# The first gate and up tiles accumulated side by side, two contraction blocks at a time

## The chip, the cores and the metric

The kernel runs as one program on the 8 cores of one Trainium2 chip, two dies of four cores. Every core executes the same instructions on its own data. The metric is the device time of one execution in microseconds, taken on the slowest of the eight cores.

Names of the engines: TensorE (PE in the rows; PEld is its weight load) multiplies matrices, VectorE (DVE) and ScalarE (ACT) work element by element, GpSimd (POOL) does small side jobs, SyncE (SP) issues the DMA transfers. They run beside each other and meet only at semaphores.

## The reference

A two-layer hybrid transformer over 512 tokens plus 16 meta tokens, width 1024. Each layer is a half-weighted SwiGLU block, an attention block, and another half-weighted SwiGLU block; only the start of the first one matters here:

```
def rms_norm(x, g, eps=EPS):
    xf = x.astype(jnp.float32)
    y = xf * lax.rsqrt(jnp.mean(xf * xf, axis=-1, keepdims=True) + eps)
    return (y * g.astype(jnp.float32)).astype(x.dtype)

def swiglu(x, w_gate, w_up, w_down):
    return (jax.nn.silu(x @ w_gate) * (x @ w_up)) @ w_down
...
    for l in range(DEPTH):
        h = h + 0.5 * swiglu(rms_norm(h, ffn1_norm[l]), ffn1_w_gate[l], ffn1_w_up[l], ffn1_w_down[l])
        hn = rms_norm(h, mix_norm[l])
        ...
        h = h + 0.5 * swiglu(rms_norm(h, ffn2_norm[l]), ffn2_w_gate[l], ffn2_w_up[l], ffn2_w_down[l])
```

## The kernel before, in words

Data lie transposed: features on the 128 partitions, tokens along the free axis. The width of 1024 is 8 contraction blocks (`KD`) of 128. A product in full float32 precision is made of three faster ones: each operand is split in a high and a low part (`w_hi`, `w_lo`; `xg[:, d, 0]`, `xg[:, d, 1]`), and a block of the contraction is high by high, high by low, low by high. With 528 tokens (`T`) in two PSUM banks of 264 columns, one block is six matmuls (`all_tokens`, line 558).

ScalarE makes a high part (line 996 for weights, 1006 for tokens), VectorE the low part from it (lines 1278 and 1288). Weights come in units; unit `u` goes through a raw slot (DMA, `load(u)`), then `split_hi(u)`, then `split_lo(u)`, and TensorE waits for `lo_ready`. The class `Splits` sets where in an engine's program a split stands: `splits.upto(v)` splits all units up to `v + 4`, so `upto(-4)` is unit 0, `upto(-3)` unit 1, `upto(-2)` unit 2 and `upto(-1)` unit 3.

The first stage is a gate/up stage: its tiles are gate and up in turn (unit 0 is the first gate tile, unit 1 the first up tile, unit 2 the second gate tile, and so on). Each tile is 8 blocks, accumulated in one of two pairs of PSUM banks; a pair is free again when VectorE has copied the tile out (`tile_out`, awaited by `tile_free`). The normalization is applied after the product, so TensorE can begin before the mean square of the tokens is known. That mean square is made in this way, for the first stage alone: ScalarE squares the eight blocks of `h` (`first_squares`, line 1232, semaphore `squared`), VectorE adds them pairwise to one (`first_pair`, lines 1329, 1346, 1347, semaphore `summed`), TensorE sums its columns with twelve matmuls of one column (`column_sums`, line 576, called by `stats`, which waits for `summed`), VectorE scales the sums (line 1310), GpSimd takes the power (line 1790), and TensorE spreads the result over the partitions (line 586). `STATS_AT[False] = (2, 4)` puts the column sums behind the fifth block of the third tile, `SPREAD_AT` puts the spread behind its eighth.

Nothing schedules the instructions: each engine's program is written out by hand in its own function (`pe`, `act`, `dve`, `pool`, `sp`), each engine runs its list strictly in order, and an instruction whose semaphore is late holds all that stands behind it. SyncE's list begins with unit 0, the parameters, the tokens `h` in four quarters of two blocks each (semaphores `h_in[0..3]`), units 1, 2 and 3 with the constants between, the masks, and the tables.

Of the kernel before, what the change touches and what calls it, by code (L numbers as in the profile page):

```python
# [27 lines left out]
KD = D // P  # L28
# [34 lines left out]
W_SLOTS = 4  # L63
# [210 lines left out]
def build(nc, x_t, w_gu, w_dn, w_ab, w_uq, w_ukv, w_abo, w_skv, w_sq, w_swo, w_gu3, w_dn3, params, row, consts,  # L274
# [12 lines left out]
    with ctx:  # L287
# [111 lines left out]
        g_buf, u_buf, s_buf, p_buf = rows  # L399
# [32 lines left out]
        tiles_ps = [ctx.enter_context(nc.psum_tensor(f"tile{i}", [P, 2, 512], F32)) for i in range(2)]  # L432
# [11 lines left out]
        hi_ready, lo_ready = sem("hi_ready"), sem("lo_ready")  # L444
        used = sem("used")
        tile_out = sem("tile_out")
        aux_full, aux_out = sem("aux_full"), sem("aux_out")
        xg_hi_ready, xg_lo_ready = sem("xg_hi_ready"), sem("xg_lo_ready")
# [19 lines left out]
        def wide(ps):  # L468

            return ps[:, :, 0:HALF_T]  # L470

        def as_wide(r):
            return r[:, 0:T].rearrange("p (c n) -> p c n", c=2)

        def banks(t):

            return tiles_ps[t.pair][:, t.bank, :] if t.near else tiles_ps[t.pair]
# [18 lines left out]
        @block.sync  # L496
        def _(sp):
            def load(u):
                un = units[u]
                if un["before"] is not None:  # L500

                    sp.wait_ge(lo_ready, un["before"] + 1)
                elif un["slot"] >= RAW_A + RAW_MORE:
                    late_free(un["slot"] - RAW_A - RAW_MORE)
                elif u >= RAW_A:

                    sp.wait_ge(o_lo, DH)
                    sp.wait_ge(m_lo, MH)
                src, raw, _, _ = shaped(u)
                sp.dma_start(raw, src).then_inc(landed[un["slot"]], 16)  # L510

            def late_free(i):

                k_tile, v_tile, _ = swa.tiles
                if i < 3:

                    sp.wait_ge(used, v_tile.last_unit + 1)
                elif i < 5:

                    sp.wait_ge(xg_lo_ready, KD * 2)  # L520
                elif i < 6:

                    sp.wait_ge(placed, proj.placed)
                elif i < 9:

                    sp.wait_ge(used, k_tile.units[0])
                else:

                    sp.wait_ge(lo_ready, k_tile.units[0])

            load(0)
            sp.dma_start(par[:, :], params).then_inc(params_in, 16)
            for part in range(4):
                ks = slice(part * KD // 4, (part + 1) * KD // 4)
                sp.dma_start(h[:, ks, :], x_t[:, ks, :]).then_inc(h_in[part], 16)
            load(1)
            load(2)
            sp.dma_start(con[:, :], consts).then_inc(consts_in, 16)
            load(3)
            sp.dma_start(m_ab[:, :], mask_ab).then_inc(masks_in, 16)  # L540
            sp.dma_start(m_swa[:, :], mask_swa).then_inc(masks_in, 16)
            sp.dma_start(lambdas[:, :], row.partition_broadcast(P)).then_inc(lambdas_in, 16)
            sp.dma_start(tab[:, :, :], tables).then_inc(tables_in, 16)
            for u in range(RAW_A, len(units)):
                load(u)
            sp.wait_ge(final_ready, 1)
            sp.dma_start(out, final).then_inc(stored, 16)
            sp.wait_ge(stored, 16)

        @block.tensor  # L550
        def _(pe):
# [52 lines left out]
            def gate_up(st):  # L604
                x = xg_near if st.near else xg
                tokens = near_tokens if st.near else all_tokens
                for n, t in enumerate(st.tiles):
                    u = t.units[0]
                    if not (st.near and n == 1):
                        pe.wait_ge(lo_ready, u + 1)  # L610
                        tile_free(t)
                    for k in range(KD):
# [14 lines left out]
                        mm = tokens(banks(t), u, k, x[:, k, :, :], k == 0, k == KD - 1)  # L627
# [361 lines left out]
        def _(act):  # L989
# [234 lines left out]
            splits.upto(-W_SLOTS)  # L1224
            act.wait_ge(params_in, 16)
            for d in range(KD):
                act.wait_ge(h_in[d // 2], 16)
                residual_hi(0, d, False)
            for d in range(KD):
                if d == 2:  # L1230
                    splits.upto(1 - W_SLOTS)
                act.activation(first_squares[d][:, :], h[:, d, :], ACT.Square).then_inc(squared, 1)
            splits.upto(-1)
            for st in stages:
# [25 lines left out]
        def _(dve):  # L1260
# [21 lines left out]
            def full(t):  # L1282
                dve.wait_ge(used, t.last_unit + 1)
# [42 lines left out]
            def first_pair(st):  # L1326
# [3 lines left out]
                                                  first_squares[j][:, :], ALU.add))  # L1330

                g, u = st.tiles[0:2]
                splits.upto(g.last_unit + 1 - W_SLOTS)
                full(g)
                dve.tensor_copy(as_wide(g_buf), wide(tiles_ps[g.pair])).then_inc(tile_out, 1)
                for i in (0, 2):
# [1 line left out]
                    read = add(i, i + 1)  # L1338
                dve.wait_ge(vec_step, read)
                add(0, 2)  # L1340
                splits.upto(g.last_unit + 2 - W_SLOTS)
                for i in (4, 6):
                    dve.wait_ge(squared, i + 2)
                    read = add(i, i + 1)
# [1 line left out]
                step(dve.tensor_tensor(first_squares[4][:, :], first_squares[4][:, :], first_squares[6][:, :], ALU.add))  # L1346
                dve.tensor_tensor(first_squares[0][:, :], first_squares[0][:, :], first_squares[4][:, :], ALU.add
                                  ).then_inc(summed, KD)
                full(u)
                dve.tensor_copy(as_wide(u_buf), wide(tiles_ps[u.pair])).then_inc(tile_out, 1)  # L1350
                splits.upto(g.last_unit + 3 - W_SLOTS)
                stats(st)
                dve.wait_ge(tile_out, u.o + 1)
                dve.tensor_tensor(g_buf[:, :], g_buf[:, :], rbc[:, :], ALU.mult).then_inc(first_scaled, 1)
# [375 lines left out]
            splits.upto(-W_SLOTS)  # L1730
            dve.wait_ge(params_in, 16)
            for d in range(KD):
                dve.wait_ge(h_in[d // 2], 16)
                residual_lo(0, d, False)
            for st in stages:
# [247 lines left out]
```

## Time and profile before

| | us |
|---|---|
| median of 3 runs | 1091.58 |
| lowest and highest | 1091.34, 1094.36 |
| span of the profiled execution, slowest core (core 4) | 1088.5 |
| spans of the eight cores | 1084.5 to 1088.5 |
| TensorE busy, core 4 | 1036.1 (95% of the span) |

The span runs from the first to the last instruction of a core. The profile gives no device time of its own for the profiled execution beside the span; the median of the timed runs is 3.1 us above the span, and that is what lies around it. The timed run and the profiled one are different executions. Times inside the trace are counted from the span's start, in us. In the rows `start us, us` stand first, then engine, line, operation, `out<-in`, the shape and the number of instructions merged in the row; in brackets stands how long the engine was idle before it and what ended the idle time. The end of a merged row is its start plus its length.

### The profile page before, as it was taken

The numbers are of one execution on the slowest core, as the hardware profiler recorded it, in microseconds if no ns is written. First come the engines' busy times: TensorE is split into PE (matmuls) and PEld (weight loads), VectorE is DVE, ScalarE is ACT, GpSimd is POOL, SyncE is SP. The second block draws the span as 40 slices with busy tenths as digits, with TensorE's granted clock in tenths as the row PEclk, the third lists the DMA queues.
The fourth block names the chain that finished last, engine by engine and source line by source line (L and its number), as shares of the span: only waits on it lengthen the run. The fifth ranks groups of instructions, "written<-read, shape, count | busy, mean of one in ns | idle before, by whom it ended". The sixth has DMA issues, their size and how long they took to land.

```text
span 1088.5 us, 18451 instructions; the slowest of 8 cores (1084.5 to 1088.5 us)
## 1 busy us (share of the span) xinstructions
PE 1036.1 (95%) x7470; PEld 988.9 (91%) x7470; DVE 701.0 (64%) x977; ACT 503.0 (46%) x843; POOL 218.6 (20%) x203
## 2 busy tenths in 40 slices
PE   5999999999999999998899999999999999868996
PEld 5999999999999999998577899999999999748973
DVE  5544542244444545657655899977698877767995
ACT  5422331232232223213544666665566665647993
POOL 0000000000001330000011354442344442101980
PEclk9999999999999999999999999999999999988999
DMA  9533433233243213213001977885577875599994
GB/s 251 153 97 91 121 100 78 62 95 97 86 126 100 78 59 97 79 30 97 20 22 57 279 242 216 253 270 173 167 232 222 261 262 164 163 300 267 281 294 146
DMA packets 66291, 168.36 MB, mean 155 GB/s; under 512 B 5152, under 2 KB 31776, under 8 KB 66080
## 3 DMA queue, kind: packets, MB, share of 16 engines
q1 hardware_dynamic: 66208, 167.20, 51.2%
q8 instruction: 59, 0.97, 0.4%
q14 instruction: 24, 0.20, 0.1%
HBM read 166.92 MB, written 0.26 MB: 154 GB/s over the span
## 4 chain that ended last, share of the span: by engine, by line
PE 81%; DVE 9%; issue 5%; DMA 2%; ACT 1%; POOL 1%; SPq 0%; POOLq 0%; DVEq 0%; ACTq 0%
PE tile L558 41%; PE tile L566 21%; PE tile L568 10%; DVE w_lo L1278 5%; PE aux L771 1%; PE tile L930 1%; DMA h<-x_t 1%; DMA raw<-w_gu 1%; PE aux L576 1%; PE tile L739 1%; PE aux L586 1%; PE aux L759 1%; ACT w_hi L996 1%; DVE neg_max L1525 0%; PE aux L690 0%
## 5 line engine op out<-in xcount | busy, mean ns | idle before, releaser
L996 ACT ACTIVATE w_hi<-raw 128x1024 fp32r<-128x1024 f32 (+2 forms) x173 | 183.3, 1062 | 357.1 <-PE tile L558 324.2
L558 PE MATMUL tile<-xg,w_hi 128*128 128x264 f32 x1760 | 289.6, 287 | 11.6 <-DVE xg L1288 10.8
L558 PEld LDWEIGHTS tile<-xg,w_hi 128*128 128x128 f32 x1760 | 245.8, 191 | 12.2 <-issue 11.5
L1278 DVE TENSOR_TENSOR w_lo<-raw,w_hi 128x1024 fp32r<-128x1024 f32 (+2 forms) x173 | 220.2, 1274 | 50.7 <-ACT w_hi L996 47.6
L566 PE MATMUL tile<-xg_near,w_hi 128*128 128x416 f32 x720 | 217.1, 367 | 2.6 <-DVE xg_near L1288 2.6
L568 PE MATMUL tile<-xg_near,w_lo 128*128 128x208 f32 x720 | 186.3, 259 | 0.0
L558 PE MATMUL tile<-xg,w_lo 128*128 128x264 f32 x880 | 178.4, 285 | 0.0
L1278 DVE TENSOR_TENSOR w_lo<-raw_more,w_hi 128x1024 fp32r<-128x1024 f32 (+1 forms) x90 | 125.5, 1400 | 21.6 <-ACT w_hi L996 19.3
L566 PEld LDWEIGHTS tile<-xg_near,w_hi 128*128 128x128 f32 x720 | 135.0, 188 | 3.7 <-DVE xg_near L1288 3.1
L568 PEld LDWEIGHTS tile<-xg_near,w_lo 128*128 128x128 f32 x720 | 137.6, 191 | 0.0
L558 PEld LDWEIGHTS tile<-xg,w_lo 128*128 128x128 f32 x880 | 136.7, 190 | 0.0
L996 ACT ACTIVATE w_hi<-raw_more 128x1024 fp32r<-128x1024 f32 (+1 forms) x90 | 100.4, 1117 | 35.6 <-PE tile L568 28.9
L558 PE MATMUL tile<-act_all,w_hi 128*128 128x264 f32 x704 | 113.9, 284 | 0.0
L566 PE MATMUL tile<-act_near,w_hi 128*128 128x416 f32 x352 | 105.7, 367 | 0.0
L558 PEld LDWEIGHTS tile<-act_all,w_hi 128*128 128x128 f32 x704 | 97.0, 188 | 0.0
L568 PE MATMUL tile<-act_near,w_lo 128*128 128x208 f32 x352 | 91.1, 259 | 0.0
L1808 POOL TENSOR_TENSOR act_near<-pn,act_near 128x208 fp32r<-128x208 f32 x44 | 62.1, 1412 | 75.8 <-ACT act_near L1017 75.8
L1772 POOL COPY square_sum<-square 128x208 f32<-128x208 f32 (+1 forms) x4 | 5.2, 1288 | 339.8 <-DVE square L1424 313.3
L558 PE MATMUL tile<-act_all,w_lo 128*128 128x264 f32 x352 | 70.8, 283 | 0.0
L568 PEld LDWEIGHTS tile<-act_near,w_lo 128*128 128x128 f32 x352 | 67.2, 191 | 0.0
L1774 POOL TENSOR_TENSOR square_sum<-square_sum,square 128x208 f32<-128x208 f32 (+1 forms) x28 | 41.8, 1494 | 125.6 <-ACT square L1057 86.4
L566 PEld LDWEIGHTS tile<-act_near,w_hi 128*128 128x128 f32 x352 | 66.0, 187 | 0.3
(261 smaller groups left out, 1457.6 us busy)
## 6 DMA issues: line engine op xcount, KB each, us to landing
raw<-w_gu SPq DMA_DIRECT2D x92, 512.0 KB, 4.3
raw_more<-w_gu SPq DMA_DIRECT2D x62, 512.0 KB, 4.8
raw<-w_dn SPq DMA_DIRECT2D x31, 704.0 KB, 5.1
raw_more<-w_dn SPq DMA_DIRECT2D x17, 704.0 KB, 5.9
raw<-w_ab SPq DMA_DIRECT2D x17, 512.0 KB, 3.8
raw<-w_abo SPq DMA_DIRECT2D x8, 512.0 KB, 4.2
w_tails<-w_gu SPq DMA_DIRECT2D x7, 512.0 KB, 7.9
raw_late<-w_gu SPq DMA_DIRECT2D x6, 512.0 KB, 11.3
```

The lines of the kernel that those rows point to most:

```text
L558: mm = pe.matmul(pair[:, bank, 0:HALF_T], wt, x[:, part, bank * HALF_T:(bank + 1) * HALF_T], start=start and n == 0, stop=stop and n == 2)
L566: pe.matmul(ps[:, 0:2 * NEAR].rearrange("p (c n) -> p c n", c=2), wh, x[:, :, 0:NEAR], start=start, stop=False)
L568: return pe.matmul(ps[:, 0:NEAR], wl, x[:, 0, 0:NEAR], start=False, stop=stop)
L576: mm = pe.matmul(aux_ps[a % 2][0:width, 0, j:j + 1], r[:, t0:t0 + width], ones[:, 0:1], start=i == 0, stop=i == len(rows_in) - 1)
L586: mm = pe.matmul(aux_ps[a % 2][:, bank, col:col + width], rstd[0:width, j:j + 1].to_broadcast([width, P]), ident[0:width, 0:width], start= ...
L739: pe.matmul(cols, dq[hd][c][:, q0:q0 + nq], dk[hd][:, ks], start=True, stop=True)
L759: mm = pe.transpose(turn_ps[0:n, bank, col * P:col * P + nq], e_buf[it["m"] % 2][0][0:nq, t0:t0 + n], ident[0:nq, 0:nq])
L771: mm = pe.matmul(value_ps, v[0:n, j, vs], pt[hd % 2][0:n, j, :], start=j == 0, stop=j == len(KEY_TILES) - 1)
L996: act.activation(hi, raw, ACT.Copy).then_inc(hi_ready, 1)
L1278: dve.tensor_tensor(lo, raw, hi, ALU.subtract).then_inc(lo_ready, 1)
L1774: pool.tensor_tensor(square_sum[:, 0:n], square_sum[:, 0:n], square[:, 0:n], ALU.add).then_inc(summed, 1)
L1808: pool.tensor_tensor(act_near[:, i, 1, :], pn[:, :], act_near[:, i, 0, :], ALU.subtract).then_inc(act_lo_ready, 1)
```

## The change

SyncE loads unit 1 between the first and the second quarter of `h`, no longer behind the fourth. TensorE takes the first two tiles together: two blocks of the gate tile, the same two blocks of the up tile, then the next two, four times over; it waits for unit 1 once, ahead of the up tile's first block. The splits move with it on ScalarE and VectorE: unit 1 between the first and second quarter of the tokens, unit 2 two squares into the squares on ScalarE and ahead of the gate tile's copy on VectorE. On VectorE the copy of the up tile and the split of unit 3 now stand ahead of the second half of the additions of squares; they stood behind them. The number of instructions stays the same on every engine.

```
             for part in range(4):
                 ks = slice(part * KD // 4, (part + 1) * KD // 4)
                 sp.dma_start(h[:, ks, :], x_t[:, ks, :]).then_inc(h_in[part], 16)
-            load(1)
+                if part == 0:
+                    load(1)
             load(2)
...
+                first = st.norm == 0 and st.stats
+                if first:
+
+                    g, up = st.tiles[0:2]
+                    for k0 in range(0, KD, 2):
+                        for t in (g, up):
+                            if k0 == 0:
+                                pe.wait_ge(lo_ready, t.units[0] + 1)
+                            for k in (k0, k0 + 1):
+                                if t is g:
+                                    pe.wait_ge(xg_lo_ready, k + 1)
+                                mm = all_tokens(banks(t), t.units[0], k, x[:, k, :, :], k == 0, k == KD - 1)
+                            if k0 == KD - 2:
+                                mm.then_inc(used, 1)
                 for n, t in enumerate(st.tiles):
+                    if first and n < 2:
+                        continue
...
             for d in range(KD):
+                if d == 2:
+                    splits.upto(1 - W_SLOTS)
                 act.wait_ge(h_in[d // 2], 16)
                 residual_hi(0, d, False)
             for d in range(KD):
                 if d == 2:
-                    splits.upto(1 - W_SLOTS)
+                    splits.upto(2 - W_SLOTS)
                 act.activation(first_squares[d][:, :], h[:, d, :], ACT.Square).then_inc(squared, 1)
...
                 g, u = st.tiles[0:2]
-                splits.upto(g.last_unit + 1 - W_SLOTS)
+                splits.upto(g.last_unit + 2 - W_SLOTS)
                 full(g)
                 dve.tensor_copy(as_wide(g_buf), wide(tiles_ps[g.pair])).then_inc(tile_out, 1)
...
                 add(0, 2)
-                splits.upto(g.last_unit + 2 - W_SLOTS)
+                full(u)
+                dve.tensor_copy(as_wide(u_buf), wide(tiles_ps[u.pair])).then_inc(tile_out, 1)
+                splits.upto(g.last_unit + 3 - W_SLOTS)
                 for i in (4, 6):
...
                 dve.tensor_tensor(first_squares[0][:, :], first_squares[0][:, :], first_squares[4][:, :], ALU.add
                                   ).then_inc(summed, KD)
-                full(u)
-                dve.tensor_copy(as_wide(u_buf), wide(tiles_ps[u.pair])).then_inc(tile_out, 1)
-                splits.upto(g.last_unit + 3 - W_SLOTS)
                 stats(st)
```

VectorE's program around the gate tile's copy to the scaling of the column sums, before (w_lo_124 is unit 2's low part, w_lo_125 unit 3's, row_143 and row_144 take the gate and the up tile):

```order
L1278 TENSOR_TENSOR w_lo_123<-raw_114,w_hi_119 128x1024 [waits hi_ready]
L1335 COPY row_143<-tile 128x528 [waits used]
L1329 TENSOR_TENSOR first_square_71<-first_square_71,first_square_72 128x528 [waits squared]
L1329 TENSOR_TENSOR first_square_73<-first_square_73,first_square_74 128x528 [waits squared]
L1329 TENSOR_TENSOR first_square_71<-first_square_71,first_square_73 128x528 [waits vec_step]
L1278 TENSOR_TENSOR w_lo_124<-raw_115,w_hi_120 128x1024 [waits hi_ready]
L1329 TENSOR_TENSOR first_square_75<-first_square_75,first_square_76 128x528 [waits squared]
L1329 TENSOR_TENSOR first_square_77<-first_square_77,first_square_78 128x528 [waits squared]
L1346 TENSOR_TENSOR first_square_75<-first_square_75,first_square_77 128x528 [waits vec_step]
L1347 TENSOR_TENSOR first_square_71<-first_square_71,first_square_75 128x528 [waits vec_step]
L1350 COPY row_144<-tile 128x528 [waits used]
L1278 TENSOR_TENSOR w_lo_125<-raw_116,w_hi_121 128x1024 [waits hi_ready]
```

The same place of VectorE's program, after (the code is 19 lines longer up to here, so line 1354 is the old 1335, 1348 the old 1329, 1368 the old 1347):

```order
L1297 TENSOR_TENSOR w_lo_124<-raw_115,w_hi_120 128x1024 [waits hi_ready]
L1354 COPY row_143<-tile 128x528 [waits used]
L1348 TENSOR_TENSOR first_square_71<-first_square_71,first_square_72 128x528 [waits squared]
L1348 TENSOR_TENSOR first_square_73<-first_square_73,first_square_74 128x528 [waits squared]
L1348 TENSOR_TENSOR first_square_71<-first_square_71,first_square_73 128x528 [waits vec_step]
L1361 COPY row_144<-tile 128x528 [waits used]
L1297 TENSOR_TENSOR w_lo_125<-raw_116,w_hi_121 128x1024 [waits hi_ready]
L1348 TENSOR_TENSOR first_square_75<-first_square_75,first_square_76 128x528 [waits squared]
L1348 TENSOR_TENSOR first_square_77<-first_square_77,first_square_78 128x528 [waits squared]
L1367 TENSOR_TENSOR first_square_75<-first_square_75,first_square_77 128x528 [waits vec_step]
L1368 TENSOR_TENSOR first_square_71<-first_square_71,first_square_75 128x528 [waits vec_step]
```

The up tile's copy and unit 3's split moved from behind the last addition to ahead of the last four; unit 2's split moved from between the additions to ahead of the gate tile's copy.

SyncE's queue at its start (raw_114 is unit 1's slot, h the quarters of the tokens):

```order
 L535 DMA h<-x_t 128x1056
 L510 DMA raw_114<-w_gu 128x1024
+L535 DMA h<-x_t 128x1056 x3
 L510 DMA raw_115<-w_gu 128x1024
```

Unit 1 passed three of the four quarters; the load of unit 2 and all behind it have the same transfers ahead of them as before.

## Rows read from the trace of the kernel before

**Rows 1.** The page: the engines' busy time on the slowest core.

```profile
PE 1036.1 (95%) x7470; PEld 988.9 (91%) x7470; DVE 701.0 (64%) x977; ACT 503.0 (46%) x843; POOL 218.6 (20%) x203
```

**Rows 2.** TensorE's waits on core 4, 0 to 400 us: total, times, longest.

```profile
PE tile L558 <- DVE xg L1288: 10.8, 1, 10.8
...
PE tile L558 <- DVE w_lo L1278: 0.2, 1, 0.2
```

**Rows 3.** Timeline of core 4, TensorE, from the first tile to the column sums.

```profile
12.26 1.08 PE L558 MATMUL tile<-xg,w_hi 128*128 128x264 f32 x4
...
13.58 1.08 PE L558 MATMUL tile<-xg,w_hi 128*128 128x264 f32 x4
...
17.94 0.65 PE L558 MATMUL tile<-xg,w_hi 128*128 128x264 f32 x4
...
18.99 0.76 PE L558 MATMUL tile<-xg,w_hi 128*128 128x264 f32 x4 [0.17 <-DVE w_lo L1278]
...
24.89 0.65 PE L558 MATMUL tile<-xg,w_hi 128*128 128x264 f32 x4
...
28.51 1.39 PE L576 MATMUL aux<-con,first_square 128*128 128x1 f32 x12
29.77 0.73 PE L558 MATMUL tile<-xg,w_hi 128*128 128x264 f32 x4
```

**Rows 4.** Timeline of core 4, ScalarE: high parts of the tokens and of unit 1.

```profile
9.02 1.36 ACT L1006 ACTIVATE xg<-h,par 128x528 fp32r<-128x528 f32 x2 [3.78 <-DMA h<-x_t]
...
10.81 1.36 ACT L1006 ACTIVATE xg<-h,par 128x528 fp32r<-128x528 f32 x2 [0.43 <-DMA h<-x_t]
...
13.05 2.62 ACT L1006 ACTIVATE xg<-h,par 128x528 fp32r<-128x528 f32 x4 [0.88 <-DMA h<-x_t]
...
16.64 1.05 ACT L996 ACTIVATE w_hi<-raw 128x1024 fp32r<-128x1024 f32 x1
```

**Rows 5.** Timeline of core 4, VectorE, the place that the order shows.

```profile
18.86 0.71 DVE L1335 COPY row<-tile 128x528 f32<-128x528 f32 x1
19.49 2.06 DVE L1329 TENSOR_TENSOR first_square<-first_square,first_square 128x528 f32<-128x528 f32 x3
21.86 1.23 DVE L1278 TENSOR_TENSOR w_lo<-raw,w_hi 128x1024 fp32r<-128x1024 f32 x1 [0.32 <-ACT w_hi L996]
23.00 1.32 DVE L1329 TENSOR_TENSOR first_square<-first_square,first_square 128x528 f32<-128x528 f32 x2
...
25.17 0.71 DVE L1347 TENSOR_TENSOR first_square<-first_square,first_square 128x528 f32<-128x528 f32 x1
25.80 0.70 DVE L1350 COPY row<-tile 128x528 f32<-128x528 f32 x1
26.41 1.22 DVE L1278 TENSOR_TENSOR w_lo<-raw,w_hi 128x1024 fp32r<-128x1024 f32 x1
```

**Rows 6.** Spans of cores 2 and 4; gate tile's copy and column sums on core 2.

```profile
core 2: 1088.2 us, clock 0.984
...
core 4: 1088.5 us, clock 0.987
...
19.84 0.71 DVE L1335 COPY row<-tile 128x528 f32<-128x528 f32 x1 [0.73 <-PE tile L558]
...
29.05 1.39 PE L576 MATMUL aux<-con,first_square 128*128 128x1 f32 x12
```

**Rows 7.** Timeline of core 4, TensorE, the third stage's longer column sums.

```profile
421.54 2.73 PE L576 MATMUL aux<-con,row 128*128 128x1 f32 x24
424.14 0.73 PE L558 MATMUL tile<-xg,w_hi 128*128 128x264 f32 x4
...
428.66 0.65 PE L558 MATMUL tile<-xg,w_hi 128*128 128x264 f32 x4
```

**Rows 8.** 424 to 428 us, core 4, then 6: PE busy, granted clock, DMA, GB/s.

```profile
424.00:428.00 4.00, 4.00 (x23) 0.60 0.07 29
...
424.00:428.00 4.00, 4.00 (x36) 1.00 0.02 6
```

More of the change, by code:

```diff
@@ L1732, in _ @@
             for d in range(KD):
+                if d == 2:
+                    splits.upto(1 - W_SLOTS)
                 dve.wait_ge(h_in[d // 2], 16)
```

## The prediction

> **What bounds the kernel now.** I read the busy shares first, then TensorE's waits over the first 400 us, then the timelines of TensorE, ScalarE and VectorE over the first 40 us, then the granted clock wherever TensorE had little to do. TensorE is busy 95% of the span [rows 1]. On core 4 its first matmul waits until 10.8 us for the first token block, and after that it waits 0.2 us for the up tile's weights [rows 2]. So the time is TensorE's work plus its few waits, and a stall put into the first tiles is paid in full, since all later work, the weight loads included, is released by TensorE's progress.
>
> The stretch the change touches: six matmuls (one block) take 1.32 us at first (12.26 to 13.58) and (28.51 - 24.89) / 5 = 0.724 us later [rows 3]. That factor of 1.8 is TensorE's lower clock level (1.2 GHz) against the upper (2.4 GHz). The gate tile's last block starts at 17.94 and ends near 18.66; the up tile starts at 18.99. The five first blocks of the third tile end at 28.51, where the column sums begin with no wait [rows 3]. VectorE ended its last addition of squares at 25.17 + 0.71 = 25.88 [rows 5]. So the sums have 28.51 - 25.88 = 2.6 us of slack. This slack is what I expect to be used up.
>
> **The token quarters and unit 1.** ScalarE takes the first quarter at 9.02, the second at 10.81, the third at 13.05, the fourth behind it with no wait [rows 4]: spacings of 1.8 to 2.2 us. TensorE starts 1.8 us behind the first quarter, and two blocks at 1.32 us keep it busy for 2.6 us. It is behind the data from the first block on and waits for no later quarter [rows 2]. What the side-by-side order is able to save here is only the gap between the tiles, 18.99 - 18.66 = 0.33 us, with 0.12 us of slower restart 0.45 us on core 4. On core 2 there is no such gap: VectorE had waited for the gate tile there, and was ready for it [rows 6].
>
> Unit 1 now lands where the second quarter did (512 KB for 528 KB), so near 10.8. High part 1.05 us [rows 4], low part 1.23 us [rows 5], ready near 13.1; TensorE wants it at 10.80 + 2.64 = 13.44. No wait on core 4; were the spacing 0.3 us longer, the wait would be 0.1 us or so. Bounds for this step: 0 to 0.2 us. The later quarters each land one place later, the second at 13.05: its first block is ready at 13.05 + 0.7 + 0.8 = 14.6, TensorE wants it at 10.80 + 4 x 1.32 = 16.1. The fourth is wanted only behind twelve blocks. No wait. Unit 2 has the same transfers ahead of it and is split on VectorE near 21, ahead of the gate tile's end. The work of the first two tiles then ends at 18.66 + 8 x 0.724 = 24.45 on core 4.
>
> The Trainium skill (DMA: Bandwidth & Descriptors, section on queues, rings and completion order) says that each DMA engine consumes its ring in order while completions of different transfers may overtake each other. By the order of the ring unit 1 takes the second quarter's place, which is what I assume; if it were overtaken the wait for it would be longer, up to a quarter's spacing. No run here shows which.
>
> **The additions of squares: the step that costs.** Each instruction is priced start to start [rows 5]: the copy of a tile 19.49 - 18.86 = 0.63, three additions 2.06, the up tile's copy 26.41 - 25.80 = 0.61, a weight split 23.00 - 21.86 = 1.14, the last four additions 25.88 - 23.00 = 2.88 us.
>
> Before, the chain began with the gate tile's copy at 18.86, behind eight blocks. Now the gate tile is complete only behind fourteen. On core 4 that is 24.45 - 2 x 0.724 = 23.00, and the copy starts 0.2 us later as before (18.86 - 18.66), at 23.20. Then 0.63 + 2.06 + 0.61 + 1.14 + 2.88 = 7.32 us: last addition done at 30.52. The up tile (done at 24.45) and the squares on ScalarE (done before 24) do not lengthen it. TensorE reaches the column sums at 24.45 + 5 x 0.724 = 28.07 and waits until 30.57: a new stall of 2.5 us. The column sums start 30.57 - 28.51 = 2.1 us later than before.
>
> On core 2 the copy started at 19.84 [rows 6]; six blocks later is 24.18, plus 7.32 is 31.50, plus 0.05; the column sums started at 29.05 and now start at 31.55, 2.5 us later. The two slowest cores were 4 and 2, at 1088.5 and 1088.2 [rows 6]; they become 1090.6 and 1090.7. The slowest core gets +2.2 us. Behind the wait in TensorE's list stand three blocks, the spread and all else; VectorE's further chain starts from the column sums and shifts by the same amount. I see nothing that gives this back. Bounds: 1.8 (VectorE's additions 5% quicker) to 2.7 us.
>
> **The clock behind the stall.** The third stage has 24 column sums in a row, 424.14 - 421.54 = 2.6 us of matmuls one column wide. On core 4 the four blocks behind them take 428.66 - 424.14 = 4.52 us, where 4 x 0.724 = 2.90 would do, 1.6 us more [rows 7], and the granted clock in 424 to 428 is 0.60; core 6 had the same sums and kept 1.00 [rows 8]. Of the eight cores five read 0.57 to 0.76 in this stretch and three 1.00. The twelve sums of the first stage (28.51 to 29.77, 1.3 us) are followed by a block at the upper level [rows 3]. Now 2.5 us without a matmul stand directly ahead of these 1.3 us: 3.8 us of little work, longer than the 2.6 us that made five cores of eight fall. I expect a fall to the lower level on most cores, which costs up to 1.6 us each, and 0.8 us where it comes early and part of it passes in the stall. On the slowest core I take 1.6. Bounds: 0 to 1.7 us.
>
> The Trainium skill (TensorE: Matmul & The Clock Gate, section on the HAM clock gate) says that the half rate is the default and activity releases it. By rows 3 and 7 that agrees: half pace behind the first wait and behind the thin matmuls. The same page, in its section on HAM oscillation, lays the fall to waits between runs of matmuls. By such waits alone, with the column sums counted as work, the clock might hold through a wait of 2.5 us; the sum would be +2.2 us, which is the first rival below.
>
> **Sum.** The profiled execution's 1088.5 us of span and 3.1 us around it make the median, 1091.6. Added: 2.2 (stall, less the gap closed) + 1.6 (clock) = 3.8 us. Predicted 1095.4 us, +0.35%.
>
> **The rivals.**
> - The stall comes, the clock holds: +2.2, 1093.8 us. For it: three of eight cores held in rows 8. Against it: the low stretch is 1.2 us longer than theirs.
> - Not slower: in executions without the profiler the quarters land further apart than in the trace. The place is the first tile, the price is the last quarter's lateness. Before, the up tile's eight blocks (5.8 us) all stand behind the last quarter; now only four blocks (2.9 us) do. It begins to count once the spacing is over 2.6 us, and to outweigh the stall and the clock it needs the last quarter some 4 us later than the 14.3 or so that rows 4 imply. Then 1091.0 us. Against it: the spacing is 1.8 to 2.2 us, the same queue on all cores.
> - The delay is made up later, in part: TensorE's later waits are for VectorE or ScalarE, and each would have to shrink. 1092.4 us. Against it: those engines are released by TensorE's own tiles.
> - Two accumulators in turn keep the clock low: if the first twelve blocks beyond the ramp ran at 1.32 us in place of 0.724, ten of them lie ahead of the gate tile's end: 10 x 0.6 = 6.0 us, with the stall 8.2, 1099.8 us. The Trainium skill tells of a kernel whose clock oscillated as it cycled through PSUM banks (TensorE: Matmul & The Clock Gate, section on a second HAM failure mode). Against it: the present blocks change bank at each matmul and run at 0.724.
>
> **Chances.** Stall and clock 0.52 (own range 1094.2 to 1096.4); stall alone 0.22; not slower 0.14; made up in part 0.08; low clock throughout 0.04. Less than 0.3% (3.3 us) can't be told from no change in this kernel. Slower by more: 0.40 of the first case, 0.04 of the second, all 0.04 of the last, 0.48. Within 0.3%: 0.12 of the first, 0.18 of the second, 0.05 of the third, 0.08 of the fourth, 0.43. Faster: 0.09 of the third. The range 1091.6 to 1096.9 leaves out the last case, two thirds of the third and the edge of the first.
>
> **What would show it.** In the changed profile: TensorE waits 2.0 to 2.7 us ahead of the column sums, released by VectorE's last addition (new line 1368); the copy of the gate tile starts near 23.2, 4.3 us later than before; no wait between the first two tiles, and unit 1's low part ready before the first pair of blocks ends; granted clock near 0.6 in the 3 to 4 us behind the sums on most cores. The prediction is wrong if TensorE finds the sums ready, or if it waits for a token quarter, or if later waits shrink by what the stall adds.

## The result: 0.48% slower, and the profile after

| | before | changed |
|---|---|---|
| median of the timed runs, us | 1092.01 | 1097.41 |
| lowest, highest | 1091.34, 1094.36 | 1096.97, 1098.66 |
| ratio, 95% interval | | 1.0048 [1.0033, 1.0063] |
| ratio in a second comparison, on another chip | | 1.0046 [1.0031, 1.0061] |
| spans of the cores in the profile | 1084.5 to 1088.5 | 1089.3 to 1094.8 |

The change costs 5.4 us, and 5.0 in the second comparison; 3.8 us was forecast, and the time lies above the forecast's range, which ended at 1096.9 us. In the changed kernel's code the products are line 559, the column sums 577, the spread 587, VectorE's last addition of squares 1368 and the gate tile's copy 1354.

Spans and mean granted clocks of three cores of the changed kernel, the two slowest among them:

```profile
core 2: 1092.1 us, clock 0.985
...
core 4: 1093.9 us, clock 0.984
core 5: 1094.8 us, clock 0.986
```

TensorE's waits over the first 100 us, core 5 (total, times, longest):

```profile
PE tile L559 <- DVE xg L1307: 12.1, 1, 12.1
PE aux L577 <- DVE first_square L1368: 2.3, 1, 2.3
PE tile L559 <- DVE row L1395: 0.6, 1, 0.6
```

The second line is new against [rows 2]; the 0.2 us for the up tile's weights is gone. TensorE waits for no later quarter of the tokens. The wait at the sums is the same on all eight cores: 2.34 or 2.35 us on each.

Core 4 of the changed kernel, timeline of ScalarE, VectorE and TensorE, answering [rows 3 to 5] (start, length, and in brackets the idle time and what ended it):

```profile
11.13 1.22 PE L559 MATMUL tile<-xg,w_hi 128*128 128x264 f32 x4 [11.13 <-DVE xg L1307]
11.15 1.06 ACT L1013 ACTIVATE w_hi<-raw 128x1024 fp32r<-128x1024 f32 x1 [0.44 <-DMA raw<-w_gu]
...
12.45 1.36 ACT L1023 ACTIVATE xg<-h,par 128x528 fp32r<-128x528 f32 x2 [0.24 <-DMA h<-x_t]
...
24.17 0.71 DVE L1354 COPY row<-tile 128x528 f32<-128x528 f32 x1 [3.81 <-PE tile L559]
24.80 2.06 DVE L1348 TENSOR_TENSOR first_square<-first_square,first_square 128x528 f32<-128x528 f32 x3
26.77 0.70 DVE L1361 COPY row<-tile 128x528 f32<-128x528 f32 x1
27.39 1.21 DVE L1297 TENSOR_TENSOR w_lo<-raw,w_hi 128x1024 fp32r<-128x1024 f32 x1
28.52 1.32 DVE L1348 TENSOR_TENSOR first_square<-first_square,first_square 128x528 f32<-128x528 f32 x2
...
30.69 0.71 DVE L1368 TENSOR_TENSOR first_square<-first_square,first_square 128x528 f32<-128x528 f32 x1
31.54 1.47 PE L577 MATMUL aux<-con,first_square 128*128 128x1 f32 x12 [2.35 <-DVE first_square L1368]
...
36.06 2.16 PE L587 MATMUL aux<-con,rstd 128*128 128x128 f32 x12
38.26 0.71 DVE L1335 COPY rbc<-aux 128x528 f32<-128x528 f32 x1 [5.04 <-PE aux L587]
...
44.60 0.61 PE L559 MATMUL tile<-xg,w_hi 128*128 128x264 f32 x3 [0.56 <-DVE row L1395]
```

VectorE idles for 3.81 us ahead of the gate tile's copy, though ScalarE ends the last square at 22.30 us, and then has ten instructions in a row (24.17 to 31.40, 7.2 us) while TensorE runs dry. From the column sums to the copy of the spread 38.26 - 31.54 = 6.7 us pass. In the kernel before the sums started at 28.51 [rows 3] and the copy of the spread on core 4 stood here:

```profile
33.59 0.71 DVE L1316 COPY rbc<-aux 128x528 f32<-128x528 f32 x1 [3.48 <-PE aux L586]
```

That was 5.1 us. The 1.6 us between the two are the clock. On all eight cores it is down in the stretch behind the sums (the third column from the right is the granted clock; the lowest and the highest of the eight readings):

```profile
core 0: us, PE busy (x), PEclk, DMA share, GB/s
33.00:37.00 4.00, 4.00 (x23) 0.57 0.00 0
...
core 7: us, PE busy (x), PEclk, DMA share, GB/s
33.00:37.00 4.00, 4.00 (x24) 0.65 0.00 0
```

For a fair account I take the mean over the eight cores of each profile and count from the first matmul, since that differs by execution (below). "Sums" is the start of the column sums, "fourth" the start of the third gate/up pair, the matmul that in the timeline above starts at 44.60:

| profile | first matmul | to the sums | of it waiting | sums to the spread's copy | to the fourth mark |
|---|---|---|---|---|---|
| before, three profiles | 10.62, 10.48, 11.25 | 17.80, 17.84, 17.92 | 0 | 5.08 | 29.21, 29.25, 29.33 |
| changed, two profiles | 11.30, 11.03 | 20.07, 20.11 | 2.35 | 6.69, 6.89 | 33.10, 33.34 |

In the first stage the change costs 33.22 - 29.26 = 4.0 us: 2.2 ahead of the sums and 1.7 behind them. The 2.2 us are the wait of 2.35, less the gap between the first two tiles that is gone (0.34 us on the mean of the 24 cores of before), plus 0.2 us of the start: the 21 blocks ahead of the sums take 2.31 us more than 21 x 0.724 in the three profiles of before and 2.53 in the two of the changed kernel, since TensorE begins at its lower level. This last term goes by execution: it is 1.8 in the filled wait below and 2.5 us in VectorE's order alone.

### The profile page after: what moved, and what is told of

It reads as the page before. It is cut to its first block, busy times and chain, and to the rows that moved or that the text cites. A ratio compares the mean times of both kernels' runs of the same rounds, so it can differ in the third digit from the quotient of the medians.

```text
span 1093.9 us, 18451 instructions; the slowest of 8 cores (1089.3 to 1094.8 us)
## 1 busy us (share of the span) xinstructions
PE 1039.7 (95%) x7470; PEld 992.2 (91%) x7470; DVE 700.9 (64%) x977; ACT 503.5 (46%) x843; POOL 218.5 (20%) x203
## 4 chain that ended last, share of the span: by engine, by line
PE 82%; DVE 10%; issue 5%; DMA 1%; ACT 1%; POOL 1%; POOLq 0%; SPq 0%; DVEq 0%; ACTq 0%
PE tile L559 41%; PE tile L567 21%; PE tile L569 10%; DVE w_lo L1297 5%; PE aux L788 1%; PE tile L947 1%; PE aux L577 1%; DMA h<-x_t 1%; PE tile L756 1%; PE aux L587 1%; PE aux L776 1%; DMA raw<-w_gu 1%; ACT w_hi L1013 0%; DVE neg_max L1543 0%; PE aux L707 0%
```

## The experiments

The first profiles of four of them (the additions in their old order, VectorE's order alone, the wait filled, unit 1's load alone) come from one chip, called the first chip below. In three of the four most or all cores ran there from about 20 us for some 160 us at a granted clock of 0.81, and the kernel before took 1107.67 us there. The ratios of that chip say little, so I read the traces on the cores that kept the full clock, and all four were run again on other chips.

**The additions in their old order.** The changed kernel, with only this of VectorE's edit undone:

```
                 add(0, 2)
-                full(u)
-                dve.tensor_copy(as_wide(u_buf), wide(tiles_ps[u.pair])).then_inc(tile_out, 1)
-                splits.upto(g.last_unit + 3 - W_SLOTS)
                 for i in (4, 6):
...
                                   ).then_inc(summed, KD)
+                full(u)
+                dve.tensor_copy(as_wide(u_buf), wide(tiles_ps[u.pair])).then_inc(tile_out, 1)
+                splits.upto(g.last_unit + 3 - W_SLOTS)
```

> The changed kernel, but VectorE makes the last four additions of squares ahead of the up tile's copy and unit 3's split, as before the change. Chain theory (the loss is VectorE's late sums plus the clock behind the wait): the sums are ready 0.61 + 1.14 = 1.75 us sooner, so TensorE waits 0.6 us at the column sums where the changed kernel waits 2.35; the clock falls on some cores at most; total 1092.1 to 1093.8 us. Start theory (the load of unit 1 between the quarters makes the first matmul and the ramp of the clock later, which the copy's start at 24.2 in place of the forecast 23.2 speaks for): at least 1.0 us stays that the wait does not explain, 1094 us or more. Side-by-side theory (alternating two accumulators costs by itself): also 1094 us or more, with a block pitch over 0.73 us in the first two tiles.

> The changed kernel with the last four additions ahead of the up tile's copy and unit 3's split, again. In its first profile two cores ran at the full clock and waited 0.60 us at the sums, with no fall of the clock there. Chain theory: 0 to 0.6 us slower than before, 1092.0 to 1092.8 us; the changed kernel's loss is all but gone with the order of three instructions.

First chip: the two cores at the full clock waited 0.60 us at the sums and did not fall. Second time: 1092.42 us, ratio 1.0013 [1.0001, 1.0025], 1.4 us slower than before: above the 0 to 0.6 us expected, though the interval reaches down into it. The waits on core 7, and the granted clock of a core that fell and one that did not:

```profile
PE aux L577 <- DVE first_square L1365: 0.6, 1, 0.6
```

```profile
core 0: us, PE busy (x), PEclk, DMA share, GB/s
30.00:34.00 4.00, 4.00 (x23) 0.57 0.37 139
core 1: us, PE busy (x), PEclk, DMA share, GB/s
30.00:34.00 4.00, 4.00 (x36) 1.00 0.38 123
```

Three cores of eight fell (0, 2, 6). Two of VectorE's instructions put back behind the additions, the up tile's copy and unit 3's split, give back about 3.6 of the 5.0 us. The traces account for nearly all of the 1.4 us left: 0.6 in the first stage up to the fourth mark, and 0.65 in the third, where all eight cores fell (below).

**VectorE's order alone.** The kernel before with only the opposite edit:

```
                 splits.upto(g.last_unit + 2 - W_SLOTS)
+                full(u)
+                dve.tensor_copy(as_wide(u_buf), wide(tiles_ps[u.pair])).then_inc(tile_out, 1)
+                splits.upto(g.last_unit + 3 - W_SLOTS)
                 for i in (4, 6):
...
-                full(u)
-                dve.tensor_copy(as_wide(u_buf), wide(tiles_ps[u.pair])).then_inc(tile_out, 1)
-                splits.upto(g.last_unit + 3 - W_SLOTS)
                 stats(st)
```

> The kernel before with the up tile's copy and unit 3's split ahead of VectorE's last four additions, and nothing else. Chain theory: the copy has to wait for the up tile (24.9 on core 4), then 0.61 + 1.14 + 2.88 us, so the sums are ready near 29.7 and TensorE waits 1.2 us; low stretch 1.2 + 1.3 = 2.5 us, about as long as the one behind which five of eight cores fell, so +1.2 to +2.8 us: 1093.2 to 1094.8 us. Start and side-by-side theories: nothing of what they blame is in it, 1092.0 us plus the 1.2 us at most.

> The kernel before with the up tile's copy and unit 3's split ahead of the last four additions, again, for its time. Two cores at the full clock waited 1.20 us at the sums in its first profile and the clock held on both. Chain theory: 1.2 us, and up to 1.6 more on cores where the clock falls; 0.1 to 0.25% slower than before, about half of the changed kernel's loss at most.

Core 3 of the second run, TensorE's wait and VectorE's copy of the up tile (idle until TensorE has finished that tile):

```profile
PE aux L576 <- DVE first_square L1350: 1.2, 1, 1.2
```

```profile
24.63 0.71 DVE L1343 COPY row<-tile 128x528 f32<-128x528 f32 x1 [2.02 <-PE tile L558]
```

On the first chip the two cores at the full clock waited 1.20 us and did not fall. The wait is 1.20 us on every core of the second run too, as worked out. Three cores fell behind it. Its time missed the expectation: 1094.45 us, 1.0035 [1.0023, 1.0048], 3.8 us where 1.2 to 2.8 were expected. The first stage explains 30.98 - 29.26 = 1.7 us of that, the third stage (below) another 0.65. The other 1.4 us stay open.

**The wait filled with work.** The changed kernel with 19 matmuls into an unused bank ahead of the wait for the sums; their product is not used:

```
                                 pe.wait_ge(consts_in, 16)
+                                for _ in range(19):
+                                    pe.matmul(aux_ps[1][:, 1, 0:HALF_T], w_hi[u % W_SLOTS][:, 0:P],
+                                              xg[:, 0, 0, 0:HALF_T], start=True, stop=True)
```

> The changed kernel with 19 matmuls of 264 columns into an unused bank (about 2.3 us) ahead of TensorE's wait for the sums; their result is never used. The wait for VectorE stays as long as it was in time. Chain theory with the clock: no fall of the granted clock near 33 us, 1.3 to 1.6 us faster than the changed kernel, 1095.8 us. If the clock is not what the rest of the loss is made of: no difference from the changed kernel, 1097.4 us.

> The changed kernel with the 19 unused matmuls ahead of the wait for the sums, again, beside the unaltered changed kernel. Chain theory: no fall of the clock near 33 us on any core, 1.3 to 1.6 us faster than the changed kernel of this group.

First chip: no core fell near 33 us. Second time, core 7, TensorE:

```profile
28.17 2.45 PE L651 MATMUL aux<-xg,w_hi 128*128 128x264 f32 x19
30.58 1.50 PE L577 MATMUL aux<-con,first_square 128*128 128x1 f32 x12
31.94 0.73 PE L559 MATMUL tile<-xg,w_hi 128*128 128x264 f32 x4
```

```profile
core 7: us, PE busy (x), PEclk, DMA share, GB/s
30.00:36.00 6.00, 6.00 (x52) 1.00 0.17 64
```

The sums still begin only when VectorE's last addition is done (30.53 us on this core), but the clock reads 1.00 on all eight cores and the block behind the sums runs at full pace. Sums to the spread's copy is 5.17 us, 1.7 less than the changed kernel beside it (6.89). 1091.96 us, 1.0016 [1.0007, 1.0025], against 1095.76 us for the changed kernel: 3.3 us less by the ratios, more than the 1.3 to 1.6 expected. The traces show 1.7 us of it behind the first sums and about 0.6 in the third stage, where five cores fell in place of eight (below); 1.0 us stays open, within what the two intervals allow. Useless work made the kernel faster: the fall of the clock is shown to be a cause of its own.

**The changed kernel again.**

> The changed kernel once more, unaltered, as the yardstick of this group. Chain theory: TensorE waits 2.35 us at the column sums on every core and the clock falls behind them on every core, sums started near 31.0 us and the fourth tile's data ready 4.0 to 4.6 us later than before; the first matmul between 10.5 and 11.3 us on the mean of the cores, since its 11.3 in the first profile was that execution's own. Start theory: first matmul again at 11.3. Time 1095.5 to 1097.5 us where before is 1092.

1095.76 us, 1.0046 [1.0031, 1.0061]; 2.35 us of wait and a fall on all eight cores; on core 3 the sums started at 29.61 and the fall came at 30.5 us, inside the sums, and the lower level lasted twice as long as on the others, 3.2 us lost in place of 1.6.

**All additions ahead of the gate tile's copy.** VectorE idles there, so I moved them:

```
                 splits.upto(g.last_unit + 2 - W_SLOTS)
-                full(g)
-                dve.tensor_copy(as_wide(g_buf), wide(tiles_ps[g.pair])).then_inc(tile_out, 1)
...
                                   ).then_inc(summed, KD)
+                full(g)
+                dve.tensor_copy(as_wide(g_buf), wide(tiles_ps[g.pair])).then_inc(tile_out, 1)
+                full(u)
```

> The changed kernel, but VectorE makes all additions of squares ahead of the gate tile's copy, in the 3 us in which it idles there. Chain theory: the last square is there near 22.4, the sums are ready near 24.6, the gate tile's copy starts no more than 0.5 us late and ahead of the third tile's need, TensorE waits nowhere; no fall of the clock near 33 us; the gap of 0.3 to 1.1 us between the first tiles is gone: 1091.2 to 1092.0 us, 0 to 0.8 us faster than before. Start theory: 0.7 us or more slower than before. Side-by-side theory: slower than before by 1 us or more.

```profile
PE tile L559 <- DVE row L1366: 1.2, 1, 1.2
```

The wait at the sums is gone and so is the fall behind them, but the gate tile's copy now comes too late for the third tile, which needs its banks: a new wait of 1.2 us on core 5, 0.5 to 1.6 on the eight. 1091.28 us, 1.0011 [1.0000, 1.0021]: 1.2 us slower than before, where 0 to 0.8 faster was expected. The estimate of "0.5 us late" was wrong because the seven additions do not fit into the idle time: on core 5 they take from 20.04 to 24.89 us, 4.9 us, where VectorE had idled 3.0 to 3.2 on the mean of the cores.

**Four additions ahead, three behind.** The gate tile's copy goes between them, the up tile's copy and unit 3's split behind all seven (the lines taken out at the old places are left out here):

```
                 add(0, 2)
...
+                dve.wait_ge(squared, 6)
+                add(4, 5)
+                full(g)
+                dve.tensor_copy(as_wide(g_buf), wide(tiles_ps[g.pair])).then_inc(tile_out, 1)
+                dve.wait_ge(squared, 8)
+                read = add(6, 7)
                 dve.wait_ge(vec_step, read)
...
+                full(u)
+                dve.tensor_copy(as_wide(u_buf), wide(tiles_ps[u.pair])).then_inc(tile_out, 1)
+                splits.upto(g.last_unit + 3 - W_SLOTS)
```

> The changed kernel, but VectorE makes four of its seven additions ahead of the gate tile's copy, the other three between the gate tile's and the up tile's copy. With all seven ahead (the run before), the copy came 1.2 us late for the third tile. Chain theory: copy near 23.4, sums ready near 26.2, TensorE waits neither at the third tile nor at the sums, from first matmul to the fourth tile's data 28.6 to 29.0 us on the mean of the cores, where before has 29.22 and the changed kernel 33.1; 0 to 0.6 us faster than before. If interleaving two tiles cost by itself, 29.5 us or more, and slower than before.

VectorE on core 5: four additions, copy, three additions, copy, split:

```profile
20.35 2.69 DVE L1348 TENSOR_TENSOR first_square<-first_square,first_square 128x528 f32<-128x528 f32 x4
22.95 0.70 DVE L1361 COPY row<-tile 128x528 f32<-128x528 f32 x1
...
25.11 0.71 DVE L1366 TENSOR_TENSOR first_square<-first_square,first_square 128x528 f32<-128x528 f32 x1
25.74 0.70 DVE L1369 COPY row<-tile 128x528 f32<-128x528 f32 x1
26.35 1.22 DVE L1297 TENSOR_TENSOR w_lo<-raw,w_hi 128x1024 fp32r<-128x1024 f32 x1
```

No wait at the third tile or the sums. 1090.01 against 1090.29 us, 0.9997 [0.9989, 1.0006]: all of the loss is gone, and nothing is gained over before. From the first matmul to the fourth mark 29.07 us, 0.2 less than before, just above the 28.6 to 29.0 expected: the gap of 0.34 us between the first two tiles is gone, and the start at the lower level took 0.14 us longer than in the profiles of before. So two tiles side by side cost nothing by themselves, and what they are worth is that gap. In time it does not beat the kernel before.

**Unit 1's load between the quarters, alone.** The kernel before with

```
                 sp.dma_start(h[:, ks, :], x_t[:, ks, :]).then_inc(h_in[part], 16)
-            load(1)
+                if part == 0:
+                    load(1)
```

> The kernel before with unit 1's load between the first and second quarter, and nothing else. Chain theory: TensorE is behind the quarters anyway, 1092.0 us, no change within 0.1%. Start theory: the first matmul starts later than the mean of 10.6 us over the eight cores (11.3 in the changed kernel), 1092.7 to 1094 us.

> The kernel before with unit 1's load between the first and second quarter alone, again, for its time beside before on one chip (its first profile: 1.35 us later at the sums than before, measured from the first matmul, since TensorE waits for the second quarter and for unit 1's split). Chain theory: 1.3 to 1.8 us slower than before, no fall of the clock near 33 us; first matmul 10.9 to 11.1 us by the start theory, 10.5 to 10.8 without it.

On core 4 of the first run (all cores kept the full clock) TensorE waits twice for tokens and once for unit 1:

```profile
PE tile L559 <- DVE xg L1289: 12.0, 2, 11.8
PE tile L559 <- DVE w_lo L1279: 0.6, 1, 0.6
```

"No change", which I expected first, was wrong. The second quarter comes 3.3 us behind the first (13.36 against 10.03) where it came 1.8 behind in [rows 4], and the gate tile alone then cannot fill the time. Second run: 1.0014 [1.0001, 1.0026], 1.5 us, as expected by then; no core fell behind the first sums. The quarters do come later, and the side-by-side order is what hides it: in the changed kernel there is no such wait.

**The load put back in the changed kernel.**

```
-                if part == 0:
-                    load(1)
+            load(1)
             load(2)
```

> The changed kernel with unit 1's load behind the four quarters again, all else as changed. ScalarE now waits for unit 1 between the first and second quarter, until about 16 us, so TensorE stands idle from 13.3 to about 18.5 us and works off all other blocks behind it: the sums still wait 2.35 us, the fourth tile's data come 4 to 5 us later than in the changed kernel, 1099 to 1102 us. Start theory: first matmul at 10.4 to 10.7 us. Execution theory: no tie to the load.

```profile
17.96 1.25 PE L558 MATMUL tile<-xg,w_hi 128*128 128x264 f32 x4 [4.42 <-DVE w_lo L1296]
...
22.08 1.07 PE L558 MATMUL tile<-xg,w_hi 128*128 128x264 f32 x4
```

1105.39 us, 1.0107 [1.0080, 1.0134], 3 us more than expected at most. The idle 4.4 us (3.5 to 5.9 on the eight cores) also postpone the upper level: at 22 us four matmuls still take 1.07 us. And behind the sums, where TensorE waits 2.34 us as in the changed kernel, the lower level lasted twice as long on five of the eight cores. Interleaving needs unit 1's early load, and the early load by itself loses time.

**Does the load delay the first matmul?** The forecast took the first matmul as unchanged, the first profile had it 0.7 us later.

> The kernel before, unaltered, for a second profile. Start theory in its last form (unit 1's load makes the first quarter land later: first matmul 10.99 us on the mean of the eight profiles with the load moved, 10.62 and 10.75 in the two without): 10.8 us or less here. Without it: anything from 10.5 to 11.3.

> The kernel before with units 1 and 2 both loaded between the first and second quarter: the suspected cause of the later first matmul, doubled. Over the eight cores the first matmul is at 10.5 and 10.6 us in two profiles of before, 10.5 to 11.3 (mean 10.99) in nine profiles with unit 1's load between the quarters. Start theory (what is queued right behind the first quarter delays it): 11.2 us or more. Execution theory (it varies by execution): 10.4 to 11.0. Either way TensorE waits for the quarters in the gate tile, some 4 us in all, so the time is 2 to 4 us over before.

> The kernel before, unaltered, on the same chip as its neighbour. Start theory: first matmul 10.4 to 10.7 us, below every neighbour with the load moved. Execution theory: anything from 10.4 to 11.3.

The kernel before had it at 10.48 in its second profile and at 11.25 us in its third; with both loads there, in the same group, 11.24 (the run with two loads gives no time: cores 2 and 3 ran at a granted clock of 0.81 for 190 us). In the ten profiles with unit 1's load alone moved it lies between 10.51 and 11.30. The third profile of before speaks against the load: this varies by execution and is not made by the change. A small effect, of 0.3 us or less, is not excluded.

**A second fall, 390 us later.** The third stage has 24 column sums in a row [rows 7, 8]. In the kernel before 5, 4 and 4 of the eight cores fell behind them in the three profiles; in the changed kernel 8 and 8. Two of the cores that kept the clock before, and the same two changed:

```profile
core 1: us, PE busy (x), PEclk, DMA share, GB/s
422.00:428.00 6.00, 6.00 (x52) 1.00 0.31 97
...
core 6: us, PE busy (x), PEclk, DMA share, GB/s
422.00:428.00 6.00, 6.00 (x52) 1.00 0.22 76
```

```profile
core 1: us, PE busy (x), PEclk, DMA share, GB/s
428.00:434.00 6.00, 6.00 (x39) 0.72 0.16 65
...
core 6: us, PE busy (x), PEclk, DMA share, GB/s
428.00:434.00 6.00, 6.00 (x38) 0.72 0.08 29
```

From the fourth mark to the first matmul of the third stage's rotation (line 684 of the kernel before) a core takes 391.45 us without the fall and 392.98 with it, 1.53 us more; one of the 13 cores of before stayed low for twice as long and took 394.5. The mean over the cores is 392.34 before and 392.99 changed, 0.65 us.

The other variants tell what this fall goes with. I count the cores that had kept the full clock up to there otherwise. Where TensorE had waited for the first column sums, every core fell in the third stage: 16 of 16 in the changed kernel, 10 of 10 with the additions in their old order, 10 of 10 with VectorE's order alone, 8 of 8 with the load put back. That holds for the 14 of these 44 that had not fallen behind the first sums too. Where TensorE had not waited there, 41 of 70 fell: 13 of 24 in before, 5 of 8 with the wait filled, 3 of 8 with four additions ahead, 4 of 8 with all ahead, 7 of 8 and 4 of 8 with unit 1's load alone, 5 of 6 with both loads. In the filled wait and with unit 1's load alone the sums come 1.2 to 1.6 us late as well, counted from the first matmul, so being late by that much does not by itself bring the fall on every core. How a wait near 29 us is tied to a fall near 428 us no run here shows.

## Why the prediction was half right

By its steps:

- *The chain of additions.* Right. Forecast: copy 4.3 us later, 7.32 us behind it, wait of 2.5 us, sums 2.1 to 2.5 us later. Measured, counted from the first matmul on the mean of the cores: copy 4.3 us later (5.0 on core 4, which ran longer at the lower level at its start), 7.2 us behind it, wait 2.35, sums 2.2 us later. The old order restored takes 1.75 us off the wait, to 0.60, and the new order alone makes the wait of 1.20 us.
- *The clock behind the stall.* Right in kind and size: forecast 1.6 us on most cores, measured 1.6 on 15 of 16 cores and 3.2 on one, 1.7 on the mean. The filled wait shows it as a cause apart from the wait.
- *The tokens and unit 1.* Right that TensorE waits neither for a later quarter nor for unit 1 in the changed kernel. That holds only with both tiles at work: with the load alone the later quarters cost 1.5 us. Unit 1 did take the second quarter's place: on core 4 ScalarE splits it at 11.15 us, ahead of the second quarter at 12.45. The gap closed was forecast 0.45 us on core 4, restart included; over 24 cores it was 0.34 on the mean.
- *Nothing else changes behind the stall.* This step failed. The prediction says that VectorE's further chain "shifts by the same amount" and puts every later fall of the clock at nothing, though [rows 8] show a stretch behind which one core fell and another did not. In the third stage three or four more cores fell to the lower level than in before, at 1.53 us each, 0.65 us on the mean.
- *The sum.* It has 3.8 us. Measured on the mean of the cores: 4.0 in the first stage, 4.6 with the third. The spans of all cores in the timed executions agree with that: in the second comparison their mean rose by 4.3 us (five executions against 25). But the metric is the slowest core, and that rose by 5.2 us there; timed: 5.0 by the ratio, and 5.4 in the first comparison, with intervals from 3.4 to 6.9. The 0.4 to 0.8 us beyond 4.6 lie within the intervals and stay open. For the slowest core more is open than for the mean: in all three profiles of before it had fallen in the third stage already, so the 0.65 us count for nothing there. The prediction took it that the slowest of eight moves as cores 4 and 2 do; that it rose by 0.9 us more than the mean may be chance, and no run here decides it.
- *The range.* The time lies above it, by 0.5 us. The bounds of the wait (2.7) and of one fall (1.7) end at 1096.0, and 0.9 us beyond them was all the room for everything else. A part of the miss is the base: the forecast started from 1091.6, the median of three runs, and over four runs before has 1092.0.
- *The rivals.* In the changed kernel the clock held on no core. The quarters did not land so late as to pay for the side-by-side order. Nothing was made up later; in the third stage the loss grew. Two accumulators in turn cost nothing: a block in the first two tiles takes 0.72 us as before.

The Trainium skill (TensorE: Matmul & The Clock Gate, section on HAM oscillation) lays such falls to waits between runs of matmuls. The trace agrees in part: the wait filled with matmuls ended the fall, though the sums themselves stood where they were. But the third stage falls on 13 of 24 cores with no wait at all, behind 2.6 us of matmuls one column wide; what TensorE did ahead of that fall was thin work, not waiting.

## What to carry to other kernels

When a tile is finished later because two are built side by side, look at what an in-order engine has queued behind its copy: here VectorE idled 3.8 us ahead of the copy and made TensorE wait 2.35 us behind it, and moving four of seven small additions ahead of it, and the other three ahead of the next copy, removed the whole loss. A wait on TensorE next to thin matmuls should be priced twice, once as the wait and once as the lower clock behind it; if it can't be removed, work in it is cheaper than idling. And price a reordering with the transfers it also moves: the early load alone loses 1.5 us, and the changed order without it 12. Where the metric is the slowest of several cores, ask of every later place at which some cores lose time whether more of them will.

## What was not expected of the hardware

- The clock's fall behind the third stage's sums costs 1.53 us on a core that has it (3.1 on the two cores, in two profiles, where the lower level lasted twice as long). It came on 44 of 44 cores that had waited for the first sums some 393 us earlier and on 41 of 70 that had not.
- 19 matmuls whose product is thrown away (2.45 us) saved 3.3 us by the ratios.
- What stood ahead of the falls in the first stage: 1.3 us of sums alone, a fall on 0 of 24 cores of before; with 0.6 us of wait, 3 of 10; with 1.2, 3 of 10; with 2.35, 24 of 24.
- The first quarter of the tokens landed between 8.7 and 9.5 us on the mean of the cores, with the same transfers ahead of it; the first matmul follows it by 1.8 us, and no edit tried here moved it beyond that spread.
